# Zero products on TensorE before x lands, and q's first products k by k on weights loaded in two halves by k

### What is the reference?

```python
def mixer_block(h, mix_norm, w_in, ...):
    xn = rms_norm(h, mix_norm)
    u = xn @ w_in                      # w_in: 1024 x 3592
    fq, fk, fv, ff, rq, rk, rv, rg = jnp.split(u, IN_SPLITS, axis=-1)
    ...
# h = h + mixer; h = h + top-4-of-32 MoE (w_gate_up, w_down: 32 experts); h = h + gated embedding
```

### Which lines change?

q's first 256 columns of weights are loaded in two pieces of 512 KB, by k, and the other 256 columns stay one piece. TensorE runs eight products of zeros, 128x256, before it waits for the identity. The products of `q0` go k by k over both column blocks, with a wait for the weights at k = 0 and k = 4. The memset that gives the zeros comes first on GpSimd, and the counts waited for on its semaphore follow.

```diff
-              ("q0", "q1", "k", ...
+              ("q0_0", "q0_1", "q1", "k", ...
...
             for n in range(2):
-                sp.dma_start(W[0][:, :, 256 * n:256 * (n + 1)], w_in[:, :, C_FQ + 256 * n:C_FQ + 256 * (n + 1)]).then_inc(ld[f"q{n}"], 16)
+                sp.dma_start(W[0][:, 4 * n:4 * n + 4, 0:256], w_in[:, 4 * n:4 * n + 4, C_FQ:C_FQ + 256]).then_inc(ld[f"q0_{n}"], 16)
+            sp.dma_start(W[0][:, :, 256:512], w_in[:, :, C_FQ + 256:C_FK]).then_inc(ld["q1"], 16)
...
+            nc.gpsimd.memset(small[:, 0:2 * P], 0.0).then_inc(s_zero, 1)
             nc.gpsimd.memset(gmrows, 0.0).then_inc(s_zero, 1)
             nc.gpsimd.memset(bmrows, 0.0).then_inc(s_zero, 1)
-            pool.wait_ge(s_zero, 2)
+            pool.wait_ge(s_zero, 3)
             pool.dma_start(bmrows[0:16, :], ...
-            nc.gpsimd.memset(small[:, 0:2 * P], 0.0).then_inc(s_zero, 1)
...
-            actE.wait_ge(s_zero, 1)
+            actE.wait_ge(s_zero, 2)
             actE.dma_start(gmrows[0:KT, :], a["mix_norm"]...
...
-                        if name == "q0" and n == 0 and k % 2 == 0:
-                            unit_saved(pe, f"xt{k // 2}")
...
+            pe.wait_ge(s_zero, 1)
+            for i in range(8):
+                mm(bank[7][:, 0:T], small[:, 0:P], small[:, 0:T], start=True, stop=True)
             pe.wait_ge(s_cmain, 16)
...
-            pe.wait_ge(ld["q0"], 16)
-            to_T("q0", W[0], (0, P), xgT)
+            b = begin("q0")
+            for k in range(KT):
+                if k % 4 == 0:
+                    pe.wait_ge(ld[f"q0_{k // 4}"], 16)
+                if k % 2 == 0:
+                    unit_saved(pe, f"xt{k // 2}")
+                for n in range(2):
+                    last = mm(b[:, n * T:(n + 1) * T], W[0][:, k, n * P:(n + 1) * P], xgT[:, k],
+                              start=(k == 0 and n == 0), stop=(k == KT - 1), skip_group_check=True)
+            last.then_inc(unit_done, 1)
```

More of the change, by code:

```diff
@@ L380, in build @@
         ld = {k: sem(f"loaded_{k}") for k in
-              ("q0", "q1", "k", "v", "rqk", "rvg", "gate0", "gate1", "branch", "out", "b_down")}
+              ("q0_0", "q0_1", "q1", "k", "v", "rqk", "rvg", "gate0", "gate1", "branch", "out", "b_down")}
         unit_done = sem("unit_done")
```

### What does the profiler show before the change?

How to read it: one execution, slowest core, us unless ns; L and a number is a source line. 1 busy time by engine, 2 the same in 40 slices (tenths; PEclk the granted TensorE clock), 3 DMA queues, 4 the chain that set the end, 5 groups by cost and what they waited for, 6 DMA issues and landing times.

```text
span 1193.0 us, 12301 instructions
## 1 busy us (share of the span) xinstructions
PE 1128.0 (95%) x5322; PEld 548.9 (46%) x5322; DVE 276.3 (23%) x736; ACT 107.2 (9%) x229; POOL 2.4 (0%) x9
## 2 busy tenths in 40 slices
PE   8999999999999999989898989898989799999997
PEld 7868886734343433434242424243434234434344
DVE  3114212332512121303030303030212021313124
ACT  1014410200000000000000000000000010000012
POOL 0000000000000000000000000000000000000000
PEclk9999999999999999999999999999999999999999
DMA  9833349379999999999999999999999999999971
GB/s 346 322 141 141 141 165 402 139 319 426 427 428 428 426 428 426 428 428 427 427 428 428 427 427 429 427 427 428 428 426 428 426 425 428 425 428 427 416 325 37
DMA packets 44984, 443.16 MB, mean 371 GB/s; under 512 B 5320, under 2 KB 9952, under 8 KB 19456
## 3 DMA queue, kind: packets, MB, share of 16 engines
q1 hardware_dynamic: 44592, 442.05, 88.5%
q10 hardware_dynamic: 304, 0.28, 0.1%
q0 software_dynamic: 32, 0.01, 0.0%
HBM read 441.28 MB, written 1.05 MB: 371 GB/s over the span
## 4 chain that ended last, share of the span: by engine, by line
PE 60%; DMA 35%; SPq 3%; ACT 1%; issue 1%; DVE 0%; DVEq 0%
DMA slot<-in_w_gate_up 26%; PE bank L1498 18%; PE bank L1577 12%; PE bank L1230 12%; DMA down_slot<-in_w_gate_up 7%; PE bank L1476 5%; SPq L525 3%; PE bank L1668 2%; PE bank L1367 2%; DMA slot<-in_w_down 2%; PE bank L1437 1%; PE bank L1238 1%; ACT gates L613 1%; PE bank L1445 1%; DMA slot<-in_w_in 1%
## 5 line engine op out<-in xcount | busy, mean ns | idle before, releaser
L1498 PE MATMUL bank<-slot,gates 128*64 128x512 f32 x1664 | 388.1, 607 | 32.5 <-DMA slot<-in_w_gate_up 31.4
L1498 PEld LDWEIGHTS bank<-slot,gates 128*64 128x64 f32 x1664 | 129.6, 140 | 278.2 <-issue 275.9
L1577 PE MATMUL bank<-slot,gates 128*64 128x512 f32 x800 | 193.0, 599 | 3.9 <-ACT gates L613 3.6
L1015 DVE TENSOR_SCALAR xnT<-bank 128x256 f32<-128x256 f32 x64 | 27.1, 424 | 388.6 <-PE bank L1498 387.9
L1577 PEld LDWEIGHTS bank<-slot,gates 128*64 128x64 f32 x800 | 64.4, 138 | 104.6 <-issue 103.4
L1498 PE MATMUL bank<-down_slot,gates 128*64 128x512 f32 x384 | 100.4, 602 | 8.0 <-DMA down_slot<-in_w_gate_up 8.0
L719 ACT ACTIVATE xnT<-xnT 128x256 f32<-128x256 f32 x64 | 26.7, 417 | 781.3 <-DVE xnT L1015 781.3
L1230 PE MATMUL bank<-xnT,slot 128*128 128x256 f32 x384 | 83.5, 379 | 0.0
L1230 PEld LDWEIGHTS bank<-xnT,slot 128*128 128x128 f32 x384 | 72.8, 190 | 10.3 <-issue 0.5
L1577 PE MATMUL bank<-down_slot,gates 128*64 128x512 f32 x224 | 63.7, 595 | 1.2 <-ACT gates L613 1.2
L1437 PEld LDWEIGHTS bank<-xnT,h 128*128 128x128 f32 x480 | 57.8, 196 | 11.8 <-issue 11.8
(11 more groups left out here) (219 smaller groups left out, 646.6 us busy)
## 6 DMA issues: line engine op xcount, KB each, us to landing
slot<-in_w_gate_up SPq DMA_DIRECT2D x101, 2048.0 KB, 35.4
slot<-in_w_down SPq DMA_DIRECT2D x47, 2048.0 KB, 33.7
down_slot<-in_w_gate_up SPq DMA_DIRECT2D x23, 2048.0 KB, 35.2
down_slot<-in_w_down SPq DMA_DIRECT2D x13, 2048.0 KB, 34.0
slot<-in_w_merge_gate SPq DMA_DIRECT2D x2, 4096.0 KB, 14.1
slot<-in_w_gate_up SPq DMA_DIRECT2D x6, 1024.0 KB, 33.0
slot<-in_w_down SPq DMA_DIRECT2D x6, 1024.0 KB, 22.3
slot<-in_w_in SPq DMA_DIRECT2D x2, 2048.0 KB, 15.6
```

The costliest lines, as they stand in the source:

```text
L1015: v.tensor_scalar(glu[b], psum[:, 0:CHUNK:2], LIMIT, None, ALU.min).then_inc(clip_sem, 1)
L1498: last = mm(bank[4 + n][c, :], xg[:, ROWS * m + j, c], w[:, 2 * FF * j + CHUNK * n:2 * FF * j + CHUNK * (n + 1)], start=False, stop=(m == ...
L1577: last = mm(bank[6 + n][c, :], actT[:, 4 * q + j, c], slot_of("dn", p, q, half)[:, D * j + CHUNK * n:D * j + CHUNK * (n + 1)], start=(q == ...
```

### How fast was the old version?

| | |
|---|---|
| time, median of 3 (lowest to highest) | 1195.15 us (1194.99 to 1195.21) |
| profiled execution, its time and its span | 1194.83 us, 1193.0 us |
| TensorE busy | 1128.0 us, 95% |
| VectorE, ScalarE busy | 276.3 us, 107.2 us |
| chain that ended last | TensorE 60%, DMA 35%, SyncE's issues 3% |
| moved | 443.16 MB, mean 371 GB/s |
| GB/s in the first six slices of 29.8 us | 346, 322, 141, 141, 141, 165 |
| TensorE waits in the first 330 us | 4.8 us for the identity, 0.8 us for q's weights, under 2 us for all else |

### What was expected?

TensorE's chain from q0 was taken to carry early gains to the end, though transfers bound the second part. Gains of 1.5 us (split load) and 0.27 us (q0's pace), together 1.8, gave 1195.15 - 1.8 = 1193.4 us, range 1192.3 to 1195.1.

### Faster or slower?

The edit hardly moved the run time (-0.14%).

The changed kernel takes 1193.70 us (median of 22 runs, 1193.00 to 1194.67) against 1195.13 us (22 runs, 1193.30 to 1197.19) for the kernel before. Between the medians lie 1.43 us, 0.12%. The ratio over the repeated runs is 0.9986, 95% interval 0.9980 to 0.9992. It lies nearer the means, 1193.78 and 1195.49 us, which are 1.71 us apart.

The account below looks back on a forecast made before the run.

Parts of the forecast that it names:

- From there TensorE is the chain, and its start moves the end: From q0's start, each stage follows the one before; the 1.8 us gain should reach the end nearly whole.
- The zeros lift the pace, the transposes end at 7 to 8 us: Before q0, zero products lift TensorE's half pace, so x's second eight transposes end near 7 to 8 us, not 8.70.
- the price of a zero product: At the kernel's start, each of the eight zero products was put at 0.43 us at the slow pace.
- Half the weights land at 8.0 us; gain 1.5 us: At q0's start, waiting for 512 KB less at 346 GB/s lands weights at 8.0 us, not 9.5; gain 1.5 us.
- VectorE's first piece: First scaled piece of xgT before q0, claimed ready by the weights' landing at 8.0 us; pieces take 0.62 us each.
- q0's products run at 0.217 us and give 0.27: In q0, 32 products at the later pace of 0.217 us take 6.93 us, not 7.20; gain 0.27 us.
- The other side of the range: At the start, slow zeros outlast x's landing and smaller loads delay later ones: 1195.4 us; slower overall had chance 0.04.

Follow-up runs that it names:

- in the old order: Changed kernel with q0's products in the old order, all k of one column block first, zeros and two loads kept: 1194.03 us, ratio 0.9983.
- zeros alone: Kernel before plus the eight zero products and early memset, one 1 MB load for q0, old product order: 1193.80 us, ratio 0.9987.
- 24 zeros: Changed kernel with 24 zero products in place of 8, all else the same: 1202.41 us, ratio 1.0050.

### Why was the prediction right in direction and size, and where its sum was wrong?

The prediction was 1193.4 us, 1.8 us under before, and 1193.70 was measured. The mechanism it named, that q0 starts earlier and the whole chain with it, is real. But its sum came near by parts that were off in both directions, and about 0.8 of the 1.43 us between the medians has a cause that it does not name, so the nearness is in good part luck.

**The main cause.** The 1.43 us between the medians have two parts. About 0.6 us are the earlier start of q0: with ten transposes put into an idle 1.15 us of TensorE at 231 us, the kernel before takes 1193.48 us and the changed one 1192.86 (ten runs each; 0 to 0.9 us at 95%). The other 0.8 us are what is left (1.43 - 0.62). The runs point to a short stretch of half granted clock near 234 us, which the trace of the kernel before has at 1.2 GHz and which costs 1.5 us when it comes: that fill alone, with the start untouched, brought the kernel before down by 1.55 us, more than the whole change. The change does not touch that place. But the changed kernel meets the stretch in fewer executions. The same fill, which keeps the stretch away, took 1.55 us from the kernel before and only 0.84 us (1193.70 to 1192.86) from the changed one. In the kernel before 21 of 22 times are at 1194.8 us or above, the levels with it, and one at 1193.3 is not. In the changed kernel six of 22 are at 1193.0 to 1193.45 us, where with the stretch its earliest traced start gave 1193.77 us and its fastest filled time, 1192.33, would give 1193.8; by this estimate at least these six ran without it. Traces alone are too few to count: both of the kernel before have the stretch, and of the five with a changed start (as it is, without zeros, in the old order, zeros alone, 24 zeros) three have it. Why a start 1 us earlier makes it rarer, for instance by moving the work against the moments at which the clock switches, is not shown.

**"From there TensorE is the chain, and its start moves the end": right.** The shift of 1.10 us at q1 is 1.08 at the first gather of the experts, near 288 us, and 1.1 at the end. A delay of 7.6 us by 16 further zero products is 7.60 us at that gather and 9.2 at the end. The expert stream, bound by its transfers at 427 GB/s, absorbs nothing: in the first 300 us SyncE waited 50.8 us for TensorE's projections alone before it could issue expert loads.

**"The zeros lift the pace, the transposes end at 7 to 8 us": nearly.** They end at 8.17 us in the profiled execution. Eight transposes take 1.04 us and not 1.97. But the price of a zero product was mis-sized: a 128x256 product in float32 is two records, so at the slow pace it takes 0.87 us and not 0.43, and the eight end at 6.3 to 7.8 us, after the identity, which lands at 4.8. (q0's 32 records are 16 products for the same reason, so four take 1.74 us and not 0.87; the sum does not use that figure.) x's transposes then wait for them. The Trainium skill, page "TensorE: Matmul & The Clock Gate", section "What's actually happening", says that "the default state is throttled, and activity releases the throttle", and that the moment depends on where a free-running count stands when the first product comes. The traces agree that TensorE starts slow and that the moment differs: with the same eight products from 1.08 us on, their row took 5.23, 5.84, 6.03 and 6.73 us in four executions. The page puts the variation from run to run at ±500 ns; the rows alone differ by 1.5 us, and the measurement decides.

**"Half the weights land at 8.0 us; gain 1.5 us": the step that was off most.** The wait for them ended at 8.44 us, and VectorE's first piece, which was taken to be ready by 8.0, ended at 8.33 us. In the kernel before, where VectorE started at 7.54 us, a piece of 0.70 us ends at 8.24; the zeros, which hold the transposes back, did not bring it forward. q0 started at 8.47, a gain of 1.05 us in that execution. Where the zeros end later VectorE alone sets it, 9.27 us in one execution and, with one undivided load, 9.97 in another, which is later than before. So the zeros and the split load work against each other in part.

**"q0's products run at 0.217 us and give 0.27": wrong.** The rows are 7.20 and 7.16 us. TensorE was at its full pace in q0 in that first trace already; the excess of 7.20 over 32 times 0.217 is the end of the last product, which the next row overlaps. From q0's start to q1's it was 7.76 and 7.71 us.

**Left out: the executions at 1196.5 us and more.** Six of the 22 times of the kernel before are that long, and none of the changed kernel. In a second trace of the kernel before, q0 took 9.05 us, as TensorE reached its full pace late, and q1 started 2.0 us later; that execution took 1196.88 us. With three transposes in the 0.8 us wait before q0 no time of ten was above 1195.1 us, where 9 of 31 beside them were above 1196.5; by chance that comes once in about thirty times, so the wait is the likely cause, not a shown one. The changed kernel waits 0.3 us there and has no time above 1194.67. It moves the mean (1195.49 to 1193.78, 1.7 us) more than the median.

**The order k by k** gave nothing: with all k of one column block first, and then all k of the other, q0's row is 7.17 us. There the product of k = 4 comes four products, 1.7 us, after the first, and found its weights landed.

**The other side of the range**, zeros that outlast x and make the kernel no faster, is half real. The zeros outlast the landing of x and the identity in every trace that has them. Without them the change took 1193.47 us, with them 1193.70; the intervals of the two against before overlap, so what the zeros are worth beside the split load is not settled.

### What carries over to other kernels?

Once a difference is 1 us or less, one trace of each kernel is not enough, and a median of eight or ten runs can mislead too (that of the unchanged kernel was 1.8 us higher in 8 runs than in the 31 beside them). Lay the traces side by side by stages, and look for a stage whose length takes one of a few values. Here that was a short half-clock stretch after an idle 1.15 us, in a place that the edit never touched; ten small transposes in the wait took 1.55 us off, more than the 1.43 of the whole change. A filler of work ahead of a load must be priced in records at the slow pace (0.43 us for one of 256 columns here), and end before the data land.

### What was not expected of the hardware?

- A single idle stretch of 1.15 us on TensorE, between narrow products, was followed by several us at a granted clock of 0.5 (1.2 GHz) in five of eight traces that left it idle, and in neither of the two that filled it. It costs 1.5 us each time.
- The granted clock in the windows read 1.00 in the first 10 us, while products and transposes ran at half pace (0.24 us and not 0.11 for a transpose). At the start of a kernel the spacing of the records tells the clock, not that column.
- The moment at which TensorE comes to its full pace differs between executions by microseconds: the row of the same eight zero products was 5.23 to 6.73 us long, and q0's row 7.20 or 9.05 us in the same kernel.
